# Fourier branch of an encoder block, computed on sums and differences of mirror tokens, with the u weights folded one group later

### Which function is being tuned?

```python
z = (rmsnorm(x, norm1_w) * (1 + scale1) + shift1) @ w_in + b_in      # x: (4, 4096, 1024)
q, k, v, u, g_a, g_b = split(z)                                      # 512, 512, 512, 512, 1024, 1024 columns
q, k = rmsnorm(q per head) * q_norm_w, rmsnorm(k per head) * k_norm_w
y_na = neighbourhood_attention(q, k, v, rpb) @ w_na_out              # 64x64 tokens, 8 heads, window 8x16
y_fn = real(fft2(u per group of 128 channels, over (4096 tokens, 128 channels), ortho)) @ w_fn_out + b_fn_out
x = x + gate1 * ((sigmoid(g_a) * y_na + sigmoid(g_b) * y_fn) @ w_o)
h2 = rmsnorm(x, norm2_w) * (1 + scale2) + shift2
x = x + gate2 * (square(relu(h2 @ w_mlp_in)) @ w_mlp_out)            # 4096 hidden columns
```

### Which lines change?

Host: the half of x that came as the other core's rows now comes as the mirror partner of every own token ((4096 - n) mod 4096), in an order that matches the own tokens gathered at stride 16. On the chip, ScalarE gathers own tokens from `hT_own` (G), VectorE forms sum and difference with the transposed partner tokens in PSUM (H), and V multiplies the sum with the 260 cosine columns and the difference with the 252 sine columns. X is one matmul instead of two, and both its results are copied out by ScalarE. Z has five matmuls of 64 columns in place of four of 128, and one copy, by VectorE and ScalarE in turn. The scaling of partner tokens multiplies by a row of (1 + scale1) * norm1_w, built at the start (`scale_row`); the shift enters by a one-row matmul (C, `ones2`), and two special tokens by A. The w steps move from the second group to the third, and their weights' load from step 4 to step 12.

```diff
-              [kind + str(idx) for kind, idx in fold], [kind + str(idx) for kind, idx in qkv], last]
+              [kind + str(idx) for kind, idx in qkv], [kind + str(idx) for kind, idx in fold], last]
...
-    fill[0].append(("T", 0, 0))
-    fill[1].append(("T", 0, 1))
     for M in range(8):
-        b = 2 + 11 * M
+        b = 4 + 11 * M
         if M < 6:
-            fill[b + 1].append(("S", 22 + 2 * M))
-            fill[b + 4].append(("S", 23 + 2 * M))
-            fill[b + 6].append(("L", 11 + M))
-            fill[b + 7].append(("D", 11 + M))
-        for t, h, at in ((0, 0, 1), (0, 1, 3), (1, 0, 7), (1, 1, 9)):
-            fill[b + at].append(("V", M, t, h, 0))
-            fill[b + at + 1].append(("V", M, t, h, 1))
-        for t, e, at in ((0, 0, 6), (0, 1, 7), (1, 0, 11), (1, 1, 12)):
-            fill[b + at].insert(0, ("X", M, t, e))
-        if M < 7:
-            fill[b + 5].append(("T", M + 1, 0))
-            fill[b + 10].append(("T", M + 1, 1))
+            fill[b - 2].append(("S", 22 + 2 * M))
+            fill[b + 1].append(("S", 23 + 2 * M))
+            fill[b + 3].append(("L", 11 + M))
+            fill[b + 4].append(("D", 11 + M, 0))
+            fill[b + 6].append(("D", 11 + M, 1))
+        for t in range(2):
+            a = b + 5 * t
+            for half in range(2):
+                fill[max(a - 7 + half, 0)].append(("G", M, t, half))
+            fill[a - 4].append(("T", M, t))
+            for part, at in enumerate((3, 2, 1, 1)):
+                fill[a - at].append(("H", M, t, part))
+            fill[a].append(("V", M, t, 0))
+            fill[a + 1].append(("V", M, t, 1))
+            for e in range(2):
+                fill[a + 4 + e].insert(0, ("X", M, t, e))
+    fill[2].append(("C",))
+    fill[5].append(("A",))
     for i in range(6):
         fill[8 + 10 * i].append(("m", 2 + i))
+        fill[9 + 10 * i].append(("W", 3 + i))
...
-            for nb in range(4):
+            for nb in (2, 3, 0, 1):
                 e.wait_ge(s_wa[nb], 16)
+                if nb >= 2:
+                    for kc in range(8):
+                        ins = e.matmul(bank(nb + 3), lhsT=screp[:, kc, :], rhs=wada_buf[nb][:, kc, :], start=(kc == 0),
+                                       stop=(kc == 7))
+                    ins.then_inc(s_gm)
...
+                    if p == 4:
+                        e.wait_ge(s_gr, 1)
...
                 elif f[0] == "V":
-                    _, M, t, h, part = f
-                    key = f[:4]
-                    if part == 0:
-                        if h == 1 and t == 0:
-                            e.wait_ge(s_mD, EVD[("T", M, 1)])
-                    for kc in range(4 * part, 4 * part + 4):
-                        lhsT = hTs[M % 2][:, kc, t * 128:(t + 1) * 128] if h == 1 else hT_own[:, kc, 2 * M + t::16]
-                        ins = e.matmul(spare(key), lhsT=lhsT, rhs=Wup[:, kc, :], start=(kc == 0), stop=(kc == 7))
-                        if kc == 0 and BEG[key] >= 3:
-                            ins._wait_ge(*emptied(key))
+                    _, M, t, part = f
+                    key = f[:3]
+                    cols = slice(260, 512) if part else slice(0, 260)
+                    if part == 0 and BEG[key] >= 3:
+                        e.wait_ge(*emptied(key))
+                    if f == ("V", 0, 0, 0):
+                        e.wait_ge(s_cr, 2)
+                    for kc in range(8):
+                        ins = e.matmul(spare(key)[:, cols], lhsT=(hdif if part else hsum)[t][:, kc, :],
+                                       rhs=Wup[:, kc, cols], start=(kc == 0), stop=False)
+                        if kc == 0:
...
                 elif f[0] == "X":
                     _, M, t, x = f
+                    own = (M, t, x) == (0, 0, 0)
+                    if own:
+                        e.wait_ge(s_mA, EVA[("A",)])
                     e.wait_ge(*emptied(f))
-                    e.matmul(spare(f), lhsT=frow[0][x], rhs=Vb[2 * t], start=True,
-                             stop=False)._wait_ge(s_mA, EVA[("V", M, t, 1)])
-                    e.matmul(spare(f), lhsT=frow[1][x], rhs=Vb[2 * t + 1], start=False, stop=True).then_inc(s_mu)
+                    ins = e.matmul(spare(f), lhsT=frow[x], rhs=Vb[t], start=True,
+                                   stop=not own)._wait_ge(s_mA, EVA[("V", M, t)])
+                    if own:
+                        ins = e.matmul(spare(f)[:, 0:260], lhsT=fself, rhs=a_ex, start=False, stop=True)
+                    ins.then_inc(s_mu)
...
                         e.wait_ge(s_xc[c % 5], 32 * (c // 5 + 1))
-                    for g in range(4):
-                        gs = slice(g * 128, (g + 1) * 128)
-                        zo = spare(f).rearrange("p (t g l) -> p g t l", t=4, g=4)[:, g]
-                        ins = e.matmul(zo, lhsT=Xc[c % 5][rows, sl, gs], rhs=Tc[c % 5][rows, sl, :],
-                                       start=True, stop=(k1 != 0))
+                    zo = spare(f)[:, 0:256].rearrange("p (s g l) -> p g s l", s=2, g=4)
+                    X, T = Xc[c % 5][rows, sl, :], Tc[c % 5][rows, sl, :]
+                    for g in range(5):
+
+                        gs = slice(g * 128, (g + 1) * 128) if g < 4 else slice(256, 260)
+                        out, even = (zo[:, g], g < 2) if g < 4 else (zo[0:4, 2], True)
+                        ins = e.matmul(out, lhsT=X[:, gs], rhs=T[:, 0:64] if even else T[:, 64:128], start=True,
+                                       stop=not (even and k1 == 0))
                         if g == 0:
                             ins._wait_ge(*emptied(f))
-                        if k1 == 0:
-                            ins = e.matmul(zo, lhsT=brow[64:65, gs], rhs=twb[64:65, :], start=False, stop=True)
+                        if even and k1 == 0:
+                            ins = e.matmul(out, lhsT=brow[64:65, gs], rhs=twb[64:65, 0:64], start=False, stop=True)
                     ins.then_inc(s_mu)
 
```

ScalarE, VectorE and the queues of GpSimd and SyncE:

```diff
-                elif f[0] == "V" and f[4] == 1:
-                    _, M, t, h, _ = f
+                elif f[0] == "G":
+                    _, M, t, half = f
+                    if M >= 1:
+                        e.wait_ge(s_g, 4 * (2 * (M - 1) + t) + 4)
+                    else:
+                        e.wait_ge(s_pj, NP)
+                    ks = slice(4 * half, 4 * half + 4)
+                    e.activation(out=hg[t][:, ks, :], in_=hT_own[:, ks, 2 * M + t::16], func=AF.Copy).then_inc(s_hg)
...
-                    e.activation(out=Vb[2 * t + h], in_=spare(f[:4]), func=AF.Copy)._wait_ge(s_mu, END[f[:4]]).then_inc(s_mA)
-                elif f[0] == "X" and f[3] == 1:
-                    _, M, t, _ = f
-                    if M >= 1:
+                    e.activation(out=Vb[t], in_=spare(f[:3]), func=AF.Copy)._wait_ge(s_mu, END[f[:3]]).then_inc(s_mA)
+                elif f[0] == "A":
+                    e.activation(out=a_ex, in_=spare(f)[0:2, 0:260], func=AF.Copy)._wait_ge(s_mu, END[f]).then_inc(s_mA)
+                elif f[0] == "X":
+                    _, M, t, x = f
+                    if M >= 1 and x == 0:
                         e.wait_ge(s_x1w[t], 32 * M)
-                    e.activation(out=X1b[t][:, 1, :], in_=spare(f), func=AF.Copy)._wait_ge(s_mu, END[f]).then_inc(s_mA)
-                elif f[0] == "Z":
+                    e.activation(out=X1b[t][:, x, :], in_=spare(f), func=AF.Copy)._wait_ge(s_mu, END[f]).then_inc(s_mA)
+                elif f[0] == "Z" and f in EVA:
                     k1 = f[1]
                     w = 1 if k1 in (0, 32) else 2
-                    zin = spare(f).rearrange("p (b s g l) -> p b s g l", b=2, s=2, l=8)
                     e.wait_ge(s_mu, END[f])
-                    if k1 == 0:
+                    if k1 == ZORD[1]:
                         e.wait_ge(s_PV, 96)
-                    e.activation(out=zcols(k1)[64:128], in_=zin[64:128, 1, 0:w], func=AF.Copy).then_inc(s_zB)
+                    e.activation(out=zcols(k1), in_=zrows(f)[:, 0:w], func=AF.Copy).then_inc(s_mA)
 
             e.wait_ge(s_qk, NQ)
             exp(0)
...
                 elif q >= 2:
                     e.wait_ge(s_tp, 2 * (q - 2) + 2)
-                for n in (2 * q, 2 * q + 1):
-                    e.tensor_scalar(out=xs[n % 4], in0=xin[n % 4], scalar1=stat[:, n:n + 1], scalar2=None,
-                                    op0=ALU.mult).then_inc(s_xs)
+                for n in [2 * q + k for k in which]:
+                    if q < 9:
+                        e.tensor_scalar(out=xs[n % 4], in0=xin[n % 4], scalar1=stat[:, n:n + 1], scalar2=None,
+                                        op0=ALU.mult).then_inc(s_xs)
+                    else:
+                        e.scalar_tensor_tensor(out=xs[n % 4], in0=xin[n % 4], scalar=stat[:, n:n + 1], in1=g_bc, op0=ALU.mult,
+                                               op1=ALU.mult).then_inc(s_xs)
 
 
             scale_x(0)
...
+            def scale_row():
+
```

(156 more changed lines are left out.)

97 lines of the change are left out of this document (46 added, 51 removed).

### Where does the old version spend its time?

How to read it: one execution, slowest core, us unless ns; L and a number is a source line. 1 busy time by engine, 2 the same in 40 slices (tenths; PEclk the granted TensorE clock), 3 DMA queues, 4 the chain that set the end, 5 groups by cost and what they waited for, 6 DMA issues and landing times.

```text
span 1050.6 us, 15911 instructions; the slowest of 8 cores (1040.3 to 1050.6 us)
## 1 busy us (share of the span) xinstructions
PE 951.3 (91%) x5930; PEld 480.6 (46%) x6032; DVE 473.4 (45%) x854; ACT 398.5 (38%) x648; POOL 213.4 (20%) x166
## 2 busy tenths in 40 slices
PE   1249998888888789999999999999999999999998
PEld 1114444565555644444444544444444444444443
DVE  1117756666666832222235653334433433344333
ACT  3147887766656822222246741111111111111110
POOL 3004225000100023433324371011501060000000
PEclk9969999999998999999999999999999999999999
DMA  9975926777686591100139681040404030000113
GB/s 181 171 140 113 187 92 161 132 138 175 88 159 187 152 140 41 41 21 21 41 106 228 226 190 52 0 80 21 141 1 80 1 121 1 1 1 21 80 61 160
DMA packets 61339, 103.82 MB, mean 99 GB/s; under 512 B 4304, under 2 KB 40272, under 8 KB 61264
## 3 DMA queue, kind: packets, MB, share of 16 engines
q0 software_dynamic: 31856, 32.25, 22.0%
q1 hardware_dynamic: 29408, 70.56, 20.6%
HBM read 122.45 MB, written 12.58 MB: 129 GB/s over the span
## 4 chain that ended last, share of the span: by engine, by line
PE 79%; DMA 8%; ACT 4%; DVE 4%; issue 3%; POOL 1%; another core or an unknown queue 1%; SPq 0%; DVEq 0%; ACTq 0%; POOLq 0%
PE ps_all L646 21%; PE ps_all L662 21%; PE ps_all L550 11%; PE ps_all L424 4%; PE ps_all L506 4%; DMA arena<-x 4%; DMA arena<-w_ada 3%; PE ps_all L596 3%; PE ps_all L593 3%; PE ps_all L428 3%; PE ps_all L624 3%; ACT arena L736 2%; PE ps_all L461 2%; PE ps_all L570 1%; DVE arena L948 1%
## 5 line engine op out<-in xcount | busy, mean ns | idle before, releaser
L646 PE MATMUL ps_all<-arena 128*128 128x512 bf16 x1004 | 222.4, 379 | 1.1
L662 PE MATMUL ps_all<-arena 128*128 128x512 bf16 x1002 | 222.1, 379 | 1.2
L800 ACT ACTIVATE arena<-ps_all 128x512 f32<-128x512 f32 x128 | 76.3, 597 | 336.3 <-PE ps_all L646 334.6
L662 PEld LDWEIGHTS ps_all<-arena 128*128 128x128 bf16 x1024 | 100.3, 98 | 120.7
L646 PEld LDWEIGHTS ps_all<-arena 128*128 128x128 bf16 x1024 | 100.0, 98 | 120.4
L1034 DVE SCALAR_TENSOR_TENSOR arena<-ps_all,arena 128x512 bf16<-128x512 f32 x128 | 88.5, 692 | 138.9 <-ACT arena L800 138.9
L1050 DVE TENSOR_TENSOR arena<-ps_all,arena 128x512 f32<-128x512 f32 x128 | 88.5, 692 | 122.4 <-PE ps_all L662 122.4
L550 PE MATMUL ps_all<-arena 128*128 128x512 bf16 x500 | 115.3, 380 | 0.6
L1134 POOL TENSOR_TENSOR arena<-arena 128x1024 bf16<-128x1024 f32 x32 | 75.4, 2364 | 114.5 <-PE ps_all L662 73.4
L736 ACT ACTIVATE arena<-ps_all 128x1280 bf16<-128x1280 f32 (+1 forms) x64 | 77.5, 1211 | 39.3 <-PE ps_all L461 38.6
L424 PE MATMUL ps_all<-arena 128*128 128x512 bf16 (+1 forms) x284 | 69.0, 387 | 20.3 <-DMA arena<-w_in 18.2
(11 more groups left out here) (110 smaller groups left out, 988.6 us busy)
## 6 DMA issues: line engine op xcount, KB each, us to landing
arena<-x SPq DMA_DIRECT2D x50, 512.0 KB, 7.9
arena<-w SPq DMA_DIRECT2D x32, 512.0 KB, 3.8
arena<-w_ada POOLq DMA_DIRECT2D x12, 1024.0 KB, 13.3
arena<-w POOLq DMA_DIRECT2D x32, 256.0 KB, 8.0
out<-arena SPq DMA_DIRECT2D x16, 512.0 KB, 2.7
arena<-w_in POOLq DMA_DIRECT2D x14, 512.0 KB, 24.2
scr_rows<-arena SPq DMA_DIRECT2D x32, 128.0 KB, 3.5
arena<-scr_rows SPq DMA_DIRECT2D x16, 256.0 KB, 3.1
```

What stands on the lines that cost most here:

```text
L646: ins = e.matmul(bank(n % 4), lhsT=W1q[qt % 2][:, kc, fc * 128:(fc + 1) * 128], rhs=h2T[:, kc, tb * 512:(tb + 1) * 512], start=(kc == 0), ...
L662: ins = e.matmul(bank(4 + n % 4), lhsT=aTq[i % 2][:, fc, tl * 128:(tl + 1) * 128], rhs=W2q[qt % 2][:, fc, hc], start=(fc == 0), stop=(fc = ...
L800: e.activation(out=sqf[n % 2], in_=bank(n % 4), func=AF.Square).then_inc(s_sqf)
```

### How fast was the old version?

| | |
|---|---|
| time, median of 3 | 1049.33 us |
| profiled execution: own time, span of its slowest core | 1052.26 us, 1050.6 us |
| spans of the 8 cores | 1040.3 to 1050.6 us |
| busy over the span | PE 951.3 us (91%), VectorE 473.4 (45%), ScalarE 398.5 (38%), GpSimd 213.4 (20%) |
| chain that ended last | PE 79%, DMA 8%, ScalarE 4%, VectorE 4% |
| exp, line 736, 128x1280 (and smaller) | 64 times, 77.5 us, 1211 ns each |
| product with the bias table, line 907 | 56 times, 46.1 us, 823 ns each |

### What happened to the run time?

Slower: a run takes 6.2% more time than it did.

The changed kernel takes 1113.51 us (median of 4 runs, 1112.42 to 1117.23) where the kernel before took 1050.03 us beside it: 1.0619 of its time, 95% interval 1.0602 to 1.0635, or 63.5 us more. These times, and those of the experiments, are of executions in which the cores of neither die ran visibly slower at a lower granted clock than the others; for the kernel with all three edits there were two such. The profiled execution took 1113.61 us; its slowest core is core 6 with a span of 1112.0 us, and all eight cores lie between 1105.4 and 1112.0 us.

A forecast was written before the change was run, and what follows sets the result against it. The prediction took attention to hang on VectorE (121 us) and ScalarE (117 us), at 133 us with waits, 16 less; with 3 us off Z, 1049.3 - 16 - 3 = 1030 us, range 1019 to 1044 us.

The forecast's parts named there:

- TensorE's load falls by about 30, to 100 us: Attention, 186 to 335 us: halved V and X save 35 to 43 us, small added matmuls bring back 6 to 8.
- VectorE's load, "121 us": Attention: from 100.87 us, sums and differences add 44, scaling 9; transposed copies (21.7) and X copies (11) go; net +20.
- ScalarE's load, "117 us": Attention: from 97.98 us, 16 V copies traded for 16 X copies, 32 gathers at 0.594 us add 19 us.
- With about 12 us of the waits kept it takes 133 us.: Attention stretch of 149 us hangs on VectorE and ScalarE; with some waits kept it takes 16 us less.
- The way to the other side, "in-order fillers delay exp, scores and sums in turn": Attention: VectorE keeps some 30 us of exp waits, 121 us of work stretch over 154, kernel 1052 us; slower 0.09.
- Z, the column transform, "3 us" less: Z stretch of 34 us: one copy per Z replaces two that follow each other; exp chain stays; 3 us saved.
- The projections, "within 1 us": Projection groups exchange w steps for others and stay within 1 us; extra matmuls at the start hide behind weight loads.

The follow-up runs named there:

- the kernel with all three edits: The changed kernel with sums and differences three items early, gathers of adjacent tokens and Z as four 128-column matmuls; 1061.2 us, ratio 1.0124 to the kernel before.

### Why was the prediction wrong?

The forecast was 1030 us (1019 to 1044), and the changed kernel took 1113.5 us, 63.5 us more than the kernel before.

**The main cause.** The changed schedule gives the PSUM bank of each transposed partner tile back late, and TensorE stands until it is free. The bank is free after the fourth of four sums and differences on VectorE, and that stood one item before TensorE's use of the result; but three spare banks go round, and for 15 of 16 tiles the next user of that bank (six times X, the row transform; five times V, the product with the u weights; two output transposes; two modulation products) comes on TensorE in the same item of attention as that last difference or in the next one, by the fill table. In the kernel before, the copy out of PSUM that freed the bank was listed in the item of the transpose itself, and the bank's next user came two items later or more. VectorE works strictly in its written order, so the last difference is behind the next product with the bias table, which needs the next exp. TensorE also keeps its order: while it stands, it issues no scores, so that no further exp can follow, and all engines drain. The trace of the slowest core has 15 such waits, 51.0 us between 190 and 385 us, of a stage (first exp to first Z) that grew by 54.5 us. With all four sums and differences moved to three items ahead (early sums, below), one tuple in the table, the kernel took 1069.8 us instead of 1113.5, the waits fell to 15.5 us, and the stage from 209.7 to 164.5 us.

**Point by point.**

- *"TensorE's load falls by about 30, to 100 us."* V has half its columns and X half its matmuls, but the busy time did not fall: 143 us in the changed stage against 135.5 us before (183 to 340 us). Two things took the saving back. The granted clock fell from 0.95 to 0.76 with the waits: in the changed kernel eight of V's half-width matmuls took 1.94 us at a clock of 0.50 and 1.02 us at 1.00, where before the change four full-width ones took 1.03 us. And the added small matmuls (the one-row shift, C and A, which bring in the shift and the two special tokens), put at 6 to 8 us, took 14.3. With the early sums the same work took 130.6 us at 0.85, still far from 100. The Trainium skill ("TensorE: Matmul & The Clock Gate", "What's actually happening") says that the throttled state is the default and that activity lifts it. In this stage the windows agree, as the clock rose when most of the waits went; in Z they do not, as the point on Z shows.
- *VectorE's load, "121 us".* Too high. It stayed at 103.7 us (104.6 before): a sum or difference of 512 bf16 columns, one operand in PSUM, took 0.415 us, not the 0.686 us of the row that served as measure, whose second operand is a float32 broadcast. The Trainium skill ("VectorE: DVE Perf Modes", "Why PSUM operands drop a tier") has a PSUM operand capped at the two-element mode and float32 at one; the two durations agree with that, though no run took the float32 and the broadcast apart. The scaling of partner tokens did get dearer, 0.752 to 1.277 us, 6 us over twelve where 9 was forecast.
- *ScalarE's load, "117 us".* Too low: 134.2 us. A gather at stride 16 took 1.128 us, priced at 0.594, and over 32 gathers that is the whole difference; reading adjacent tokens it took 0.629. The Trainium skill ("SBUF — State Buffer", "Door 1: The DMA port swizzle") says that each access that crosses to a new 16-byte line pays a penalty; the near doubling at a stride of 32 bytes agrees. But it cost almost nothing: with the gathers alone made to read adjacent tokens (other tokens than the transform needs, same sizes) the kernel took 1112.65 us, and beside the early sums they gave 4 us, near the noise.
- *"With about 12 us of the waits kept it takes 133 us."* This is the step that failed. It took the stretch as the largest load, 121 us, plus 12 us of the old waits. The stretch (first exp to first Z) took 209.7 us, with TensorE busy 143.4, ScalarE 134.2 and VectorE 103.7; TensorE alone waited 51.0 us for the bank. The waits of a stage are set by who must answer whom in which item, and the change rewrote that table; the old waits said nothing about the new ones.
- *The way to the other side, "in-order fillers delay exp, scores and sums in turn", at 1052 us.* This came nearest: fillers in a fixed order did delay the scores. But it saw VectorE's old waits for exp kept, priced at 5 us more for the stretch, and not TensorE's new waits for a bank, and slower was given 0.09. Each new wait lasts through the rest of a round of exp and product, 3.4 us on average, 15 times.
- *Z, the column transform, "3 us" less.* It took 4.6 us more. The single copy was no loss: with Z's matmuls wide again, and the copies as changed (so that the result is laid out wrongly), Z took 32.3 us against 33.4 before. In its narrow form (four matmuls of 64 columns and a fifth on 4 columns of weights) TensorE stayed at half clock for nearly the whole of Z, and its records fill the windows (9.9 of 10 us) at 0.50. With Z as four matmuls of 128 columns the clock was back at 1.00 about 10 us into Z, and the kernel took 1106.0 us instead of 1113.5, and 1064.0 instead of 1069.8 beside the early sums. Why the narrow form does not lift the clock stays open.
- *The projections, "within 1 us".* The first exp came 6 us later in the changed kernel's profile and 3 to 5 us later in those of the experiments. The matmuls added at the start are hidden, as forecast: the first projection matmul starts at 46.2 us against 46.9 before (means over the cores). The delay arises in the projection groups behind it, where the last matmul starts at 183.8 us against 178.8. No run took the order of the weight steps or the added scaling row apart, so its cause stays open.

In sum, of the 63.5 us the late sums and differences are 44, the clock that their waits cost included (no run took clock and waits apart), the narrow Z 6 to 7, the stride of the gathers up to 4. With the sums early, Z wide and the gathers adjacent, the kernel still took 1.0124 of the time before, 13 us more, so that even then the work taken from TensorE had not become time; 15.2 us of the waits for the last difference were still there. Where the other microseconds go stays open.

### What carries over to other kernels?

Where engines work in a fixed order and share a ring of buffers, write down for each buffer the item in which its last reader runs and the item in which its next writer runs. If both fall into the same round of the main chain, such a turn can cost most of a round (3.4 us on average here), however idle the engines look; the loads by engine give only a lower bound for a rescheduled stage. A filler with smaller matmuls can also lose its gain through TensorE's clock, so read the granted clock of the stage before and after.

### What did the runs show of the hardware?

- The granted clock stayed at 0.50 from 400 to 430 us while TensorE's records filled the time (29.74 of 30 us), with Z made of 64-column matmuls, every fifth on 4 columns of weights (some 130 matmuls of all kinds per 10 us). With four of 128 columns it came back to 1.00 in the same place. So here a full busy share in the profile did not bring the clock back.
- Eight matmuls of 260 columns took 1.94 us where the granted clock was 0.50, and eight of 252 took 1.02 us where it was 1.00, two microseconds later on the same core.
- ScalarE copies 512 bf16 elements per partition from SBUF to SBUF in 0.629 us when they are adjacent, and in 1.128 us at a stride of 16 elements.
- VectorE adds a bf16 tile in PSUM to one in SBUF, 512 columns, in 0.415 us, against 0.686 us where the second operand is a float32 broadcast.
